# A two-layer decoder step: reordered experts, rows gathered in two parts, and a dispatch that streams X

### What is the reference?

```python
def hier_moe(x, ...):
    g_idx = jnp.argmax(p_group, axis=-1)                       # one of 4 groups
    top_p, top_i = lax.top_k(p_in, TOP_K)                      # 2 of its 4 experts
    expert_id = g_idx[:, None] * EXPERTS_PER_GROUP + top_i
    ...
    h = jax.nn.silu(jnp.einsum('td,edf->tef', xt, w_gate)) * jnp.einsum('td,edf->tef', xt, w_up)
    y = jnp.einsum('tef,efd->td', h * combine[:, :, None], w_down)

for l in range(DEPTH):                                         # DEPTH = 2, D_MODEL = 1024
    ...
    xp = layer_norm(ALPHA * xp + hier_moe(xp, *moe_w), ln_ffn_g[l], ln_ffn_b[l])
```

### What does the change do?

- The experts are computed in the order 0, 4, 8, 12, 1, 5, ..., so the last four to run belong to four different groups and no token has more than one of them.
- Once the first 12 outputs are stored, GpSimd gathers the rows of every tile that lie in them (two gathers a tile, two buffers in turn), and VectorE adds them into `X` between its work for experts 14 and 15 and after it. Indices that point elsewhere are out of bounds and skipped; the buffers are zeroed beforehand.
- After the last store, one gather and one addition a tile bring the rows of the last four experts. The normalization works on `X` in place.
- `dispatch` holds the one-hot matrix and streams 512 columns of `X`, twice a tile. Its result is not turned, so it is copied to `XE0`, turned by eight transposes and copied again.

```diff
+EXPERT_AT = [4 * (i % 4) + i // 4 for i in range(NE)]
+LATE = 12
...
-                    src = lay(a[["w_gate", "w_up", "w_down"][k]], l)[bass.ds(e, 1)]
+                    src = lay(a[["w_gate", "w_up", "w_down"][k]], l)[bass.ds(EXPERT_AT[e], 1)]
...
-                pool.wait_ge(ov_done, count(l, ov_done, 1))
+                pool.wait_ge(xd_made, count(l, xd_made, 4))
+                pool.memset(arena[:, 0:2 * D], 0.0).then_inc(zero_ready, 1)
+                pool.memset(arena[:, kv_at:kv_at + 4 * D], 0.0).then_inc(zero_ready, 1)
+                pool.memset(arena[:, kv_at + 4 * D:kv_at + 7 * D], 0.0).then_inc(zero_ready, 1)
+                pool.wait_ge(zero_ready, 3 * l + 4)
+                pool.wait_ge(slots_ready, count(l, slots_ready, 3))
+                n_over = pool.value_load(over_i[0:1, 0:1], min_val=0, max_val=OVER)
+
+                def pick_up(out, idx, signal, n=SLOTS):
+                    pool.indirect_dma_start(out=out, out_offset=None, in_=ys[0:n, :], in_offset=bass.IndirectOffsetOnAxis(ap=idx, axis=0),
+                                            bounds_check=n - 1, oob_is_err=False).then_inc(signal, 16)
+
+                for q in range(2):
+                    pool.wait_ge(ye_stored[q], count(l, ye_stored[q], 16 * (LATE // 2)))
                 for t in range(TILES):
-                    if t >= 4:
-                        pool.wait_ge(v_used, count(l, v_used, t - 3))
+                    if t >= 2:
+                        pool.wait_ge(early_used, count(l, early_used, t - 1))
                     for k in range(2):
                         p = ORDER.index(t)
-                        pool.indirect_dma_start(out=G[t % 4][0:rows(t), k, :], out_offset=None, in_=ys,
-                                                in_offset=bass.IndirectOffsetOnAxis(ap=slot_i[0:rows(t), k, p:p + 1], axis=0)
-                                                ).then_inc(g_loaded[t % 4], 16)
+                        pick_up(G[t % 2][0:rows(t), k, :], slot_e[0:rows(t), k, p:p + 1], gathered[TILES + t % 2], LATE * C)
...
+                for q in range(2):
+                    pool.wait_ge(ye_stored[q], count(l, ye_stored[q], 16 * NE // 2))
+                for t in range(TILES):
+                    p = ORDER.index(t)
+                    pick_up(GL[t][0:rows(t), :], slot_l[0:rows(t), p:p + 1], gathered[t])
...
-                act.activation(XET[:, 0, 0:4, 0:C], v3(PS[:, 0, 0:4 * C], 4), ACT.Copy).then_inc(xd_taken, 1)
+                act.activation(XE0[:, 0:512], PS[0:C, 0, :], ACT.Copy).then_inc(xd_taken, 1)
+                act.wait_ge(xd_made, count(l, xd_made, 3))
+                act.activation(XET[:, 0, 0:4, 0:C], v3(PS[:, 0, :], 4)[:, :, 0:C], ACT.Copy).then_inc(xd_taken, 1)
...
-                dve.tensor_copy(XET[:, 0, 4:8, 0:C], v3(PS[:, 1, 0:4 * C], 4)).then_inc(xd_taken, 1)
+                dve.tensor_copy(XE0[:, 512:D], PS[0:C, 1, :]).then_inc(xd_taken, 1)
                 own.link(dve.tensor_scalar(GEA, GEA, -1e6, 1e6, ALU.mult, ALU.add))
                 own.link(dve.tensor_tensor(posf, posf, GEA, ALU.add))
                 own(pick(slot_b[:, :, :], posf, 0, EARLY))
+                dve.wait_ge(xd_made, count(l, xd_made, 4))
+                dve.tensor_copy(XET[:, 0, 4:8, 0:C], v3(PS[:, 1, :], 4)[:, :, 0:C]).then_inc(xd_taken, 1)
...
+                def late_slots():
+
+                    big = 1e6
+                    own.link(dve.tensor_copy(SL, slot_i[:, :, :]))
+                    own(dve.tensor_scalar(IS_LATE, SL, float(LATE * C), None, ALU.is_ge))
...
+                    own(dve.scalar_tensor_tensor(out=slot_e[:, :, :], in0=IS_LATE, scalar=big, in1=SL, op0=ALU.mult, op1=ALU.add))
...
+                    own.link(dve.tensor_tensor(W_E, w12[:, :, :], IS_LATE, ALU.mult))
+                    own.link(dve.tensor_tensor(KT2, W_E, W_O, ALU.subtract))
+                    own(dve.tensor_tensor(W_E, w12[:, :, :], W_E, ALU.subtract))
+                    own(dve.tensor_tensor(W_L, KT2[:, 0, :], KT2[:, 1, :], ALU.add))
...
+                    own(dve.tensor_scalar(slot_l[:, :], KT1, big, None, ALU.add))
+                    own.settle()
+                    dve.sem_inc(slots_ready, 1)
+
+                def add(t, k, weights):
+
+                    r, p = rows(t), ORDER.index(t)
+                    return dve.scalar_tensor_tensor(out=X[0:r, t, :], in0=G[t % 2][0:r, k, :], scalar=weights[0:r, k, p:p + 1], in1=X[0:r, t, :],
+                                                    op0=ALU.mult, op1=ALU.add)
+
+                def early_add(t):
+                    dve.wait_ge(gathered[TILES + t % 2], row_seen(l, TILES + t % 2, 2 * (t // 2) + 2))
+                    own.link(add(t, 0, W_E))
+                    add(t, 1, W_E).then_inc(early_used, 1)
+
                 turn_e(1)
                 h_mul(0)
                 for e in range(1, NE):
                     if e + 1 < NE:
                         turn_e(e + 1)
                     h_mul(e)
+                    if e == NE - 1:
+                        early_add(2)
                     ye_copy(e - 1)
+                    if e == 1:
+                        late_slots()
+                    if e == NE - 2:
+                        dve.wait_ge(scattered, l * (16 * 2 * TILES) + 16 * 2 * TILES)
+                        dve.wait_ge(scattered2, l * (16 * 2 * EARLY) + 16 * 2 * EARLY)
+                        early_add(0)
+                        early_add(1)
+                early_add(3)
                 ye_copy(NE - 1)
+                early_add(4)
...
-                def picked(t, k):
-
-                    r, q, p = rows(t), t % 2, ORDER.index(t)
-                    if k == 0:
-                        dve.wait_ge(g_loaded[t % 4], l * (64 if t % 4 == 0 else 32) + (64 if t == 4 else 32))
-                        if t >= 2:
-                            dve.wait_ge(x_ready, count(l, x_ready, TILES + t - 1))
-                    return dve.scalar_tensor_tensor(out=VV[0:r, q, :], in0=G[t % 4][0:r, k, :], scalar=w12[0:r, k, p:p + 1],
-                                                    in1=VV[0:r, q, :] if k else X[0:r, t, :], op0=ALU.mult, op1=ALU.add)
-
-                own.link(picked(0, 0))
+                dve.wait_ge(early_used, count(l, early_used, TILES))
+
+                def late_add(t):
+
+                    r, p = rows(t), ORDER.index(t)
+                    dve.wait_ge(gathered[t], row_seen(l, t, 1))
+                    dve.scalar_tensor_tensor(out=X[0:r, t, :], in0=GL[t][0:r, :], scalar=W_L[0:r, p:p + 1], in1=X[0:r, t, :],
+                                             op0=ALU.mult, op1=ALU.add).then_inc(v_used, 1)
+
+                late_add(0)
                 for t in range(TILES):
-                    own.settle()
-                    picked(t, 1).then_inc(v_used, 1)
                     dve.wait_ge(v_used, count(l, v_used, t + 1))
-                    stats(VV[0:rows(t), t % 2, :], t % 2)
+                    stats(X[0:rows(t), t, :], t % 2)
                     if t + 1 < TILES:
-                        own(picked(t + 1, 0))
-                    gain(TILES + t + 1, VV[0:rows(t), t % 2, :], t, t % 2)
+                        late_add(t + 1)
+                    gain(TILES + t + 1, X[0:rows(t), t, :], t, t % 2)
...
-                    for c in range(KC):
-                        ins = pe.matmul(PS[:, c // 4, C * (c % 4):C * (c % 4) + C], X[0:r, t, c::KC], OH[0:r, p, :],
-                                        start=(p == 0 and c % 4 == 0), stop=(p == TILES - 1), skip_group_check=True)
-                        if p == TILES - 1 and c % 4 == 3:
+                    for half in range(2):
+                        ins = pe.matmul(PS[0:C, half, :], OH[0:r, p, :], X[0:r, t, 512 * half:512 * half + 512], start=(p == 0), stop=(p == TILES - 1),
+                                        skip_group_check=True)
+                        if p == TILES - 1:
                             ins.then_inc(xd_made, 1)
+
+                def turn_first():
+
+                    pe.wait_ge(xd_taken, count(l, xd_taken, 2))
+                    for half in range(2):
+                        for i in range(4):
+                            ins = pe.transpose(PS[:, half, P * i:P * i + C], XE0[:, 4 * half + i::KC], ident[0:C, 0:C])
+                        ins.then_inc(xd_made, 1)
 
...
+                keep_clock()
+                turn_first()
                 keep_clock()
                 g_step(0)
...
-    c[:, C_EC:C_EC + NE] = e * C
-    c[:, C_GAP:C_GAP + NE] = (NE - 1) * C - e * C
+    at = np.argsort(EXPERT_AT)
+    c[:, C_EC:C_EC + NE] = at * C
+    c[:, C_GAP:C_GAP + NE] = (NE - 1) * C - at * C
```

More of the change, by code:

```diff
@@ L104, in e_load, with seen, row_seen @@
     return e // 3 + (0 if slot >= RING else {0: 3, 1: 2}.get(slot, 1))
+EXPERT_AT = [4 * (i % 4) + i // 4 for i in range(NE)]
+LATE = 12
+MORE_GATHERS = [1] * TILES + [6, 4] + [0] * (KVS - TILES - 2)
+def seen(l, i, n):
+    return l * (16 * (len(range(i, KV_USES, KVS)) + MORE_GATHERS[i])) + 16 * n
 def kv_seen(l, u):
```

(109 more changed lines are left out.)

### What does the profiler show before the change?

How to read it: one execution, slowest core, us unless ns; L and a number is a source line. 1 busy time by engine, 2 the same in 40 slices (tenths; PEclk the granted TensorE clock), 3 DMA queues, 4 the chain that set the end, 5 groups by cost and what they waited for, 6 DMA issues and landing times.

```text
span 1217.7 us, 19217 instructions
## 1 busy us (share of the span) xinstructions
PE 1110.4 (91%) x8002; PEld 846.5 (70%) x8002; DVE 575.7 (47%) x1176; ACT 300.8 (25%) x632; POOL 115.4 (9%) x123
## 2 busy tenths in 40 slices
PE   6999999998999999999299999998999999999940
PEld 5877667656878888886287766765678798888620
DVE  0247367676345422221563726676725452222228
ACT  1232375334111100001031336823321100000010
POOL 0000002131002300000300000213200230000030
PEclk9999999999998899999699999999999989999975
DMA  9592035366407899998830001626560389999943
GB/s 333 202 356 72 22 104 174 128 224 228 173 1 280 255 372 366 355 353 297 283 108 13 1 22 38 193 88 237 197 254 23 107 303 351 352 354 357 338 165 119
DMA packets 84500, 249.51 MB, mean 205 GB/s; under 512 B 10960, under 2 KB 44348, under 8 KB 73148
## 3 DMA queue, kind: packets, MB, share of 16 engines
q1 hardware_dynamic: 68124, 187.17, 44.3%
q0 software_dynamic: 16288, 61.09, 14.9%
HBM read 201.76 MB, written 50.26 MB: 207 GB/s over the span
## 4 chain that ended last, share of the span: by engine, by line
PE 82%; DVE 7%; DMA 6%; issue 3%; ACT 2%; POOL 1%; SPq 0%; DVEq 0%; ACTq 0%
PE PS L1932 19%; PE PS L1539 13%; PE PS L1938 9%; PE PS L1821 6%; PE PS L1706 4%; PE PS L1489 4%; PE PS L1875 3%; PE PS L1631 3%; PE PS L1741 3%; DMA ring<-in_cache,idx_i 2%; PE PS L1590 2%; PE PS L1651 2%; PE PS L1674 2%; DVE arena L1153 1%; DVE arena L1453 1%
## 5 line engine op out<-in xcount | busy, mean ns | idle before, releaser
L1932 PEld LDWEIGHTS PS<-arena,ring 128*128 128x128 f32 x1408 | 162.7, 194 | 15.9 <-issue 15.9
L1932 PE MATMUL PS<-arena,ring 128*128 128x112 f32 x1408 | 163.2, 278 | 3.1 <-issue 2.8
L1539 PE MATMUL PS<-xt_mem,ring 128*128 128x288 f32 x640 | 157.6, 407 | 0.0
L1539 PEld LDWEIGHTS PS<-xt_mem,ring 128*128 128x128 f32 x640 | 120.8, 190 | 35.9 <-issue 3.2
L621 POOL DMA_INDIRECT ring<-in_cache,idx_i x48 | 45.7, 951 | 460.7 <-PE PS L1539 264.2
L1153 DVE STREAM_TRANSPOSE arena<-ring 128x1280 f32<-128x1280 f32 x48 | 70.3, 1493 | 31.9 <-DMA ring<-in_cache,idx_i 29.1
L1938 PE MATMUL PS<-ring,arena 128*112 128x512 f32 x176 | 79.2, 592 | 0.0
L1932 PEld LDWEIGHTS PS<-arena,catT 128*128 128x128 f32 x640 | 72.9, 192 | 7.8 <-issue 7.8
L1422 DVE COPY arena<-PS 112x512 f32<-112x512 f32 x32 | 22.1, 692 | 118.6 <-PE PS L1938 61.3
L1932 PE MATMUL PS<-arena,catT 128*128 128x112 f32 x640 | 73.1, 275 | 2.2 <-issue 2.2
L1404 DVE STREAM_TRANSPOSE arena<-arena 128x1024 f32<-128x1024 f32 x30 | 61.1, 2036 | 21.6 <-DMA arena<-xs 21.6
(11 more groups left out here) (332 smaller groups left out, 1679.2 us busy)
## 6 DMA issues: line engine op xcount, KB each, us to landing
ring<-in_w_gate SPq DMA_DIRECT2D x22, 1024.0 KB, 13.2
ring<-in_w_up SPq DMA_DIRECT2D x22, 1024.0 KB, 13.9
ring<-in_w_down SPq DMA_DIRECT2D x22, 1024.0 KB, 15.6
arena<-xs SPq DMA_DIRECT2D x120, 128.0 KB, 10.4
ys<-arena SPq DMA_DIRECT2D x32, 448.0 KB, 15.1
ring<-in_w_in SPq DMA_DIRECT2D x12, 1024.0 KB, 12.0
xs<-zero SPq DMA_DIRECT2D x1, 11776.0 KB, 38.4
catT<-in_w_gate SPq DMA_DIRECT2D x10, 1024.0 KB, 15.4
```

What stands on the lines that cost most here:

```text
L1539: ins = pe.matmul(PS[:, bank, 0:n], w[:, c, P * j:P * j + P], xT[:, c, lo:lo + n], start=(c == 0), stop=(c == KC - 1))
L1932: ins = pe.matmul(PS[:, 2 + q, C * n:C * n + C], w[:, c, P * (n % 2):P * (n % 2) + P], XET[:, q, c, 0:C], start=(c == 0), stop=(c == KC - 1))
```

### How long did it take before?

| what | before |
|---|---|
| median of 3 runs | 1225.87 us (1218.89 to 1229.63) |
| the profiled execution, its span | 1219.58 us, 1217.7 us |
| TensorE busy, share of the span | 1110.4 us, 91% |
| VectorE busy | 575.7 us, 47% |
| GpSimd busy | 115.4 us, 9% |
| share of TensorE in the chain that ended last | 82% |
| mean DMA rate over the span | 205 GB/s |
| 380 to 400 us: granted TensorE clock, DMA share, rate | 0.71, 0.99, 396 GB/s |
| 400 to 410 us: the same | 0.73, 0.65, 209 GB/s |
| 1132 to 1150 us: the same | 0.91, 1.03, 369 GB/s |
| copy of 112x512 from PSUM on VectorE (L1422), mean | 692 ns |
| 128-row gather from `ys`, issue to landing | 4.2 to 13.4 us |

### What did the forecast say?

TensorE was taken to set the time around the first dispatch, VectorE alone over the last layer's five tiles. Savings of 7 + 5.4 + 5 less 5 us gave 12.4 us less: 1213 us, between 1200 and 1226.

### Faster or slower?

The edit cost 1.8% of the run time.

The changed kernel takes 1242.36 us (median of 6 runs, 1232.79 to 1247.51) beside 1220.28 us for the kernel before on the same chip. The ratio is 1.018, interval 1.0124 to 1.0236: 1.8% slower. The prediction was 1213 us. Medians are of all executions of a kernel, while ratios leave out those in a slower state of the chip, so a ratio can differ a little from the quotient of its medians.

What follows compares the result with a forecast made beforehand.

Steps and rivals of the forecast that it cites:

- the price of the early additions: End of each layer on VectorE: additions of tiles 2 and 3 ahead of the last two copies cost 2.5 us a layer.
- The sum: Whole kernel: 7 (dispatch) + 5.4 (layer ends) + 5 (last layer's tiles) - 5 (early additions) = 12.4 us less.
- the strongest way to slower: Early gathers land late among weights, VectorE holds last copy 8 to 10 us a layer, dispatch gives nothing: about 1238 us.
- The dispatch: Dispatch in each layer: TensorE reaches expert 0 some 7 us earlier, of which 3.5 us a layer is kept, 7 in all.
- the eight transposes: New dispatch on TensorE: turning the copied result takes eight transposes, priced at 2 x 1.03 us.
- The end of a layer: After the last store: one addition, about 1 us of gather issue and 0.4 us of SyncE hops go, about 2.7 us a layer.
- The five tiles of the second layer: Last layer's end, paced by VectorE alone: an addition of 1.24 us leaves each of four later tiles, 5 us less.
- From the last copy to the first tile's statistics: Stretch at each layer's end with last store, gather and additions in series: about 2.7 us less a layer.

### Why was the prediction wrong?

The forecast was 1213 us, 12.4 us less, with 0.52 for faster by over 1% and 0.09 for slower; the kernel became 1.8% slower.

**The main cause.** VectorE works in program order, and the early additions of tiles 0 and 1 stand ahead of the product that the last expert's second matmuls need, those of tiles 2 and 3 ahead of the last two copies of expert output. All of them wait for gathers that themselves wait for a store. In the first layer VectorE stood 10.05 us for the first gather and TensorE 8.12 us for VectorE. With those additions alone moved behind that product and those copies, the loss of 1.8% was gone (1226.35 us, ratio 1.0001, 0.9947 to 1.0054), although the ten early gathers of the first layer started within 0.7 us of before the move and carried the same rows. With everything of the change but the dispatch the loss stayed (1240.22 us, ratio 1.0164), and with the dispatch alone or the new order of experts alone none was measured (1220.71 us, ratio 1.0009, and 1227.84 us, ratio 1.0001, each within 0.6%).

**The step that failed: the price of the early additions.** The sum took 2.5 us a layer for the additions of tiles 2 and 3 standing ahead of the last two copies. The trace adds up to 13.4 us in the first layer: TensorE's wait of 8.1, its last matmuls at the lower clock 6.46 instead of 3.60 us (2.9), and the last copy ending 3.1 us behind the last matmul instead of 0.7 (2.4). In the second layer it is 4.8 + 1.8 + 4.5 = 11.1 us. For tiles 0 and 1, whose additions stand ahead of the last product, the sum had no term and gave no reason; that holds only if their gathers have landed when VectorE comes to them. They had not: the store that they wait for was issued at 542.7 us, 2.4 us after its rows were ready, because SyncE was still issuing weight loads, and took 16.90 us while weights filled the DMA engines. So the first gathers began only at 560.5 us, and VectorE was there at 561.5. The profile of the kernel before had shown such landings: its last store landed in 3.07 us, but the median of all 32 was 15.1. The prediction did name a like mechanism as the strongest way to slower, the last copy held up by 8 to 10 us a layer and 1238 us. What it had wrong there was the chance, 0.09 for slower by over 1%, and it did not name the product for which TensorE waited.

**The dispatch.** The forecast was that TensorE would reach expert 0 some 7 us earlier and keep 3.5 us of it a layer, since expert 1's rows would be held up by full DMA engines. The mechanism is right, but nothing was kept: in the first layer TensorE came to expert 0 about 9 us earlier and waited 8.34 us for those rows. The scatters were issued 6 us earlier (the last at 394.5 instead of 400.5 us), but the last took 9.05 us to land, so the reloads began at 403.6 us instead of 404.3. Of the rest, the lower clock after the wait took 1.7 us. Expert 1's matmuls ended at 419.95 us, before the change at 419.51, and with the dispatch alone the ratio was 1.0009. A part of the 2 us by which TensorE came sooner than forecast is a misreading: the eight transposes were priced at 2 x 1.03 us, but 1.03 us was the time of eight in the old trace, and the new ones took 1.15 us.

**The end of a layer.** Here the forecast held. The five tiles of the second layer were to take 5 us less and took 5.3 less (30.5 to 25.2). From the last copy to the first tile's statistics 2.7 us less a layer was forecast; the trace has 15.1 to 9.0 us in the first and 13.1 to 11.3 in the second. The 6.1 us of the first layer are in part luck: 1.7 us come from the store (4.79 to 3.10 us) and 2.0 from the gather (5.57 to 3.56 us), which landed sooner than before now that they ran some 11 us later. Without such differences in landing it is about 2.4 us in the first layer and 2.6 in the second, near the forecast. Together these terms give back 6.1 + 1.8 + 5.3 = 13.2 us, and the hold-up of 13.4 + 11.1 us outweighs them.

**Why the better order only breaks even.** With the additions moved down, those of tiles 2 to 4 come after the last copy, and each waits for a gather that needs one of two buffers to be freed. From the end of the last matmul to the first statistics it is then 19.2 us in the first layer and 21.4 in the second, where the kernel before has 15.8 and 13.8. The shorter tiles pay back 5.3 of these 10.9 us. The two profiled executions took the same time (1219.78 and 1219.58 us) because TensorE came to its last matmuls sooner, by 5.4 us over both layers, and one profile of each does not show why. More buffers would be the next thing to try; it was not tried.

**What stays open.** The profiled executions are 14.6 us apart and the medians 22. In the profiled one TensorE lost a further 6.9 us before the experts run 11th to 15th of the second layer and gained 3.2 us in the first. The DMA rate is 320 GB/s between 1100 and 1140 us, where before it was 355; rates from 310 to 373 GB/s were seen over such stretches of all kernels, so one profile of each does not tell whether the change has a part in it. Nor is it settled why the changed kernel with its stores issued by ScalarE still took 1242.2 us: its stores landed in 9.2 us instead of 14.1, TensorE no longer waited for the early additions, but it waited 12.2 and 16.2 us in the two layers before experts. Landings of the weights do not settle it: they rose from 11.9 to 20.6 us in the first layer and fell from 19.6 to 14.5 in the second.

### What carries over to other kernels?

Work moved into an earlier stage to use an idle engine must not stand, in that engine's program, ahead of anything that the bottleneck needs, unless its data is certain to be there: put it behind the last such instruction first, and price it by the longest landing time of what it waits for, not by its own duration. Before shortening a stage, look at which transfer the next stage waits for; if it lands just in time already and the DMA engines are full, as here, the gain can end there. And read a landing time from the busy part of a stage, not from its quiet end.

### What did the runs show of the hardware?

- A store of 448 KB took 3.10 us from issue to landing at the end of the first layer (DMA share 0.47) and 16.90 us among weight loads, at a DMA share of 1.03 and 372 GB/s. When ScalarE issued the stores, their median among the experts was 9.2 and 9.8 us in the two layers; with SyncE, which issues the weights too, it was 13.8 to 19.7 us in the other kernels of this case. The Trainium skill, page "DMA: Bandwidth & Descriptors", section "Queues, rings and completion order", says that a DMA engine takes turns between the queues it has work for; the direction agrees.
- A wait of TensorE cost more than its length. After 8.34 us without work the next expert's matmuls took 9.04 us instead of 7.37, at a granted clock of 0.50 between 408 and 412 us, the lower of its two levels (1.2 of 2.4 GHz); after 8.12 us, 6.46 instead of 3.60.
- Matmuls of 112 columns whose stationary operand is read with a stride of eight elements took 475 ns each at a granted clock of 1.00, where those with a contiguous operand took 228 ns; their weight-load records last 335 ns, those of the others 194 ns. At granted clocks of 0.67 and 0.54 they took 481 and 512 ns, so the clock hardly changed them. That the weight load sets their pace is likely and was not tested.
